# The first norm of the second token half: from a row product on VectorE to matmuls with a diagonal of factors

## The diff under test

Half B's norm is made as half A's is: eight tiles of matmuls, each of five pieces (four of 128 tokens, one of 32), `stage` rows by the diagonal of factors, into a pair of PSUM banks. They are issued inside steps 4 and 5, before products 1, 3, 5 and 7, four tiles to a step. A fourth ring with one place (banks 2 and 3) holds them, so each tile waits until VectorE has released the one before. ScalarE takes the high part out of PSUM with the gain, VectorE the low part, also from PSUM. The matmuls of ones, the copies of the factors into `rs`, and VectorE's product with them go. The convolution steps of half A in steps 3 to 6 become 8, 3, 3, 8 (they were 10, 10, 2, 2), and the last step takes what is left. The memory of the last 32 token rows is placed elsewhere. What ScalarE does at step 7 in the usual place is the sigmoid that stood inside the norm's loop.

```diff
-        want = (0, 0, 8, 10, 10, 2, 2)[s] if s < 7 else 8
+        want = (0, 0, 8, 8, 3, 3, 8)[s] if s < 7 else 8
...
-        RINGS = [(0, 4), (4, 4), (6, 2)]
+        RINGS = [(0, 4), (4, 4), (6, 2), (2, 2)]
...
-            if key[0] == "xn":
-                eng.wait_ge(h_ready["A"], key[1] + 1)
+            if key[0] in ("xn", "xnB"):
+                eng.wait_ge(h_ready["AB"[key[0] == "xnB"]], key[1] + 1)
...
-            def row_factors():
-
-                b = take(("mean", "mix0B"), "B")
+            def half_b(k):
+
+                b = take(("xnB", k), "B", 3)
                 for t in range(4, 9):
                     pe.wait_ge(diag_b, t - 3)
                     w = P if t < 8 else TS
                     o = ps[:, b, P * (t - 4):P * (t - 3)] if t < 8 else ps[:, b + 1, 0:TS]
-                    ins = nc.tensor.matmul(o, ones_d[0:w, :], diag[0:w, t, 0:w], start=True, stop=True)
+                    ins = nc.tensor.matmul(o, stage[t][0:w, P * k:P * (k + 1)], diag[0:w, t, 0:w], start=True, stop=True)
                 ins.then_inc(pfull[b], 1)
...
-                    if s == 4:
-                        row_factors()
+
+                if s in (4, 5):
+
+                    nxt[0] = s - 4
+
+                def ahead(k, s=s):
+                    if s == 0:
+                        half_a(k + 2)
+                    if s in (4, 5) and k % 2:
+                        half_b(4 * (s - 4) + k // 2)
...
-                if s and SEQ1[s - 1][0] == "g" and s != 7:
+                if s and SEQ1[s - 1][0] == "g":
                     sigmoid(sig)
                     sig += 1
...
-                if s == 5:
-                    key = ("mean", "mix0B")
-                    full(act, key)
-                    b = place[key][0]
-                    nc.scalar.activation(rs[:, 512:N["B"]], ps[:, b + 1, 0:TS], ACT.Copy)
-                    nc.scalar.activation(rs[:, 0:512], ps[:, b, :], ACT.Copy).then_inc(fr(key), 1)
-                if s in (5, 6):
+                if s in (4, 5):
                     taps("A", products_a(s))
-                    for k in range(4 * (s - 5), 4 * (s - 4)):
-                        n_hi_part("mix0B", k)
-                        if (s, k) == (6, 5):
-                            sigmoid(sig)
-                            sig += 1
+                    for k in range(4 * (s - 4), 4 * (s - 3)):
+                        key = ("xnB", k)
+                        full(act, key)
+                        b, gain = place[key][0], col[:, C_MIX[0] + k:C_MIX[0] + k + 1]
+                        nc.scalar.activation(hi_["B"][:, k, 0:512], ps[:, b, :], ACT.Copy, scale=gain)
+                        nc.scalar.activation(hi_["B"][:, k, 512:], ps[:, b + 1, 0:TS], ACT.Copy, scale=gain
+                                             ).then_inc(h_hi["B"], 1)
...
-                if s in (5, 6):
-                    if s == 5:
-                        for q in range(8, 18):
-                            freed(dve, ("xt", q))
-                    norm_parts("mix0B", C_MIX[0], 4 * (s - 5), 4 * (s - 4))
+                if s in (4, 5):
+                    for k in range(4 * (s - 4), 4 * (s - 3)):
+                        dve.wait_ge(h_hi["B"], k + 1)
+                        b, gain = place["xnB", k][0], col[:, C_MIX[0] + k:C_MIX[0] + k + 1]
+                        nc.vector.scalar_tensor_tensor(lo_["B"][:, k, 0:512], ps[:, b, :], gain,
+                                                       f(hi_["B"][:, k, 0:512]), ALU.mult, ALU.subtract)
+                        nc.vector.scalar_tensor_tensor(lo_["B"][:, k, 512:], ps[:, b + 1, 0:TS], gain,
+                                                       f(hi_["B"][:, k, 512:]), ALU.mult, ALU.subtract
+                                                       ).then_inc(h_ready["B"], 1)
```

More of the change, by code:

```diff
@@ L185, in build @@
             diag = sb("diag", [P, 9, P], F32, c)
+            stage8 = sb("stage8", [TS, D], F32, c)
         with ExitStack() as c:
@@ L194, in build @@
         s_ = [sb(f"s{s}", [P, N["B"]]) for s in range(2)]
-        with ExitStack() as c:
-            stage8 = sb("stage8", [TS, D], F32, c)
         with ExitStack() as c:
@@ L343, in _ @@
         def _(pe):
-            user, used, to_free, nxt = [None] * 8, [0] * 8, [0] * 8, [0, 0, 0]
+            user, used, to_free, nxt = [None] * 8, [0] * 8, [0] * 8, [0, 0, 0, 0]
             n_load = [0]
@@ L360, in take @@
                 used[b] += 1
-                to_free[b] += key[0] != "xn"
+                to_free[b] += key[0] not in ("xn", "xnB")
                 place[key] = (b, used[b], h, to_free[b])
@@ L528, in mid @@
                         before_conv.extend(user[4:8])
-                    if s == 4:
-                        row_factors()
+                if s in (4, 5):
[5 more added lines that the diff above has]
+                        half_b(4 * (s - 4) + k // 2)
                 proj(h, (w, h, c), "mix0", n_of[w, c], last=(h == "B" or c < SOLO), mid=mid,
-                     ahead=(lambda k: half_a(k + 2)) if s == 0 else None)
+                     ahead=ahead)
             def channel_mean(k):
@@ L995, in n_hi_part @@
                     full(act, after)
-                act.wait_ge(xn_ready, KD * sum(e[:2] != "ln" and e != "mix0A" for e in EV[:i]) + k + 1)
+                act.wait_ge(xn_ready, KD * sum(e[:2] != "ln" and e not in BY_ROW for e in EV[:i]) + k + 1)
                 nc.scalar.activation(hi_[h][:, k, :], full_[h][:, k, :], ACT.Copy).then_inc(h_hi[h], 1)
@@ L1106, in _ @@
                     act.wait_ge(row_rs, 4)
-                    nc.scalar.activation(rsc[:, 4:9], rsc[:, 4:9], ACT.Copy, scale=float(D)).then_inc(row_rs, 1)
-                    act.wait_ge(row_rs, 5)
                     for t in range(4, 9):
@@ L1536, in x_norm @@
                 if k == 0:
[L1537 to L1540, removed]
+                    dve.wait_ge(rs_ready, i - 1)
                 nc.vector.scalar_tensor_tensor(full_[h][:, k, :], xs(h, k), col[:, gain + k:gain + k + 1],
@@ L1692, in _ @@
                     late_params()
-                if s in (5, 6):
-                    if s == 5:
-                        for q in range(8, 18):
-                            freed(dve, ("xt", q))
-                    norm_parts("mix0B", C_MIX[0], 4 * (s - 5), 4 * (s - 4))
+                if s in (4, 5):
[7 more added lines that the diff above has]
+                                                       ).then_inc(h_ready["B"], 1)
+                if s == 5:
+                    for q in range(8, 18):
+                        freed(dve, ("xt", q))
                 conv("A", *CONV_A[s])
@@ L2146, in _ @@
                 if s == 8:
-                    full(pool, ("xt", 17))
+                    full(pool, ("xnB", KD - 1))
                     pool.wait_ge(row_sq, 9)
```

## The program it belongs to

```python
def rms_norm(x, g):
    xf = x.astype(jnp.float32)
    y = xf * lax.rsqrt(jnp.mean(xf * xf, axis=-1, keepdims=True) + RMS_EPS)
    return (y * g.astype(jnp.float32)).astype(x.dtype)

def conv_glu_in(h, w_pw1, b_pw1):
    u = h @ w_pw1 + b_pw1
    a, gate = jnp.split(u, 2, axis=-1)
    return a * jax.nn.sigmoid(gate)
...
# layer 0
    hp, hs = rms_norm(xp, g_mix[i]), rms_norm(xs, g_mix[i])
    gp = conv_glu_in(hp, w_pw1[j], b_pw1[j])      # 1024 -> 2 x 1024 channels
    gs = conv_glu_in(hs, w_pw1[j], b_pw1[j])
    # causal depthwise convolution of width 31, layer norm, silu, second product,
    # residual; then a SwiGLU block; layer 1 has attention and a SwiGLU block
```

## The kernel as it stood

| | |
|---|---|
| time, median of three | 2221.06 us (2220.89 to 2221.09) |
| profiled execution | 2222.57 us, span 2220.8 us |
| PE busy | 2198.6 us (99%) |
| VectorE (DVE) busy | 1160.3 us (52%) |
| ScalarE (ACT) busy | 1058.6 us (48%) |
| GpSimd (POOL) busy | 1123.5 us (51%) |
| PE's share of the chain that ended last | 92% |

### Its profile

How to read it: one execution, slowest core, us unless ns; L and a number is a source line. 1 busy time by engine, 2 the same in 40 slices (tenths; PEclk the granted TensorE clock), 3 DMA queues, 4 the chain that set the end, 5 groups by cost and what they waited for, 6 DMA issues and landing times.

```text
span 2220.8 us, 34667 instructions
## 1 busy us (share of the span) xinstructions
PE 2198.6 (99%) x13856; PEld 1998.3 (90%) x13856; DVE 1160.3 (52%) x1897; ACT 1058.6 (48%) x1720; POOL 1123.5 (51%) x568
## 2 busy tenths in 40 slices
PE   9899999999999999999999999999999999999999
PEld 7798878888889799999999898888888989999999
DVE  5998788953424555555553455555554152222223
ACT  6556664434435655555552465656565332222222
POOL 3786899975456434333334644433434543343443
PEclk9999999999999999999999999999999999999999
DMA  4111323333333522222222343222222223332222
GB/s 154 48 48 58 90 86 96 96 95 95 95 95 91 114 86 77 77 77 79 75 85 87 90 98 92 80 85 82 81 86 86 86 77 95 105 97 89 92 86 88
DMA packets 313646, 194.15 MB, mean 87 GB/s; under 512 B 40375, under 2 KB 286735, under 8 KB 313487
## 3 DMA queue, kind: packets, MB, share of 16 engines
q1 hardware_dynamic: 311608, 190.83, 28.9%
q10 hardware_dynamic: 1878, 1.11, 0.2%
HBM read 184.39 MB, written 5.10 MB: 85 GB/s over the span
## 4 chain that ended last, share of the span: by engine, by line
PE 92%; DVE 4%; POOL 2%; ACT 1%; issue 1%; DMA 0%; SPq 0%; DVEq 0%; POOLq 0%; ACTq 0%
PE ps L401 63%; PE ps L661 15%; PE ps L668 7%; PE ps L632 1%; PE ps L617 1%; PE ps L435 1%; DVE hB L1541 1%; DVE hBl L1546 1%; PE ps L593 1%; PE ps L592 1%; POOL accp L2119 1%; DVE ps L1649 1%; POOL rs L2098 0%; POOL wlo L2088 0%; PE ps L468 0%
## 5 line engine op out<-in xcount | busy, mean ns | idle before, releaser
L2088 POOL TENSOR_TENSOR wlo<-raw,whi 128x1024 fp32r<-128x1024 f32 x342 | 847.6, 2479 | 1031.6 <-PE ps L401 653.1
L958 ACT ACTIVATE whi<-raw 128x1024 fp32r<-128x1024 f32 x342 | 361.8, 1058 | 599.2 <-PE ps L401 341.6
L401 PE MATMUL ps<-hBh,whi 128*128 128x272 f32 x2112 | 435.2, 290 | 6.0 <-DVE gxA L1608 3.6
L401 PE MATMUL ps<-hBl,whi 128*128 128x272 f32 x2112 | 436.8, 290 | 0.8
L401 PE MATMUL ps<-hAh,whi 128*128 128x512 f32 x1056 | 410.5, 392 | 3.7 <-ACT s L1071 1.6
L401 PE MATMUL ps<-hAl,whi 128*128 128x512 f32 x1056 | 408.1, 390 | 0.2
L1744 DVE TENSOR_TENSOR x<-ps,x 128x512 f32<-128x512 f32 (+1 forms) x368 | 260.0, 707 | 249.2 <-PE ps L668 190.8
L401 PEld LDWEIGHTS ps<-hBh,whi 128*128 128x128 f32 x2112 | 331.8, 190 | 8.6 <-issue 4.1
L401 PEld LDWEIGHTS ps<-hBl,whi 128*128 128x128 f32 x2112 | 330.8, 189 | 2.4 <-DVE hBl L1546 2.4
L401 PE MATMUL ps<-hBh,wlo 128*128 128x272 f32 x2112 | 291.0, 290 | 0.0
L401 PEld LDWEIGHTS ps<-hBh,wlo 128*128 128x128 f32 x2112 | 273.5, 188 | 2.5 <-issue 1.9
(11 more groups left out here) (263 smaller groups left out, 3188.2 us busy)
## 6 DMA issues: line engine op xcount, KB each, us to landing
raw<-in_w_gate_dram SPq DMA_DIRECT2D x88, 512.0 KB, 3.8
raw<-in_w_up_dram SPq DMA_DIRECT2D x88, 512.0 KB, 3.8
raw<-in_w_down_dram SPq DMA_DIRECT2D x88, 512.0 KB, 3.6
raw<-in_w_pw_dram SPq DMA_DIRECT2D x38, 512.0 KB, 3.8
raw<-in_w_qkv_dram SPq DMA_DIRECT2D x32, 256.0 KB, 3.6
raw<-in_w_o_dram SPq DMA_DIRECT2D x64, 128.0 KB, 2.8
stage<-in_x_prompt_dram SPq DMA_DIRECT2D x8, 512.0 KB, 5.4
raw<-in_w_qkv_dram SPq DMA_DIRECT2D x8, 512.0 KB, 3.6
```

What stands on the lines that cost most here:

```text
L401: ins = nc.tensor.matmul(o, wt[n % 2][:, P * k:P * (k + 1)], src[h][:, k, c0:c0 + w], start=start, stop=stop)
L958: nc.scalar.activation(whi[n % 2][:], raw[n % 2][:], ACT.Copy).then_inc(w_hi, 1)
L2088: nc.gpsimd.tensor_tensor(wlo[n % 2][:], raw[n % 2][:], f(whi[n % 2][:]), ALU.subtract).then_inc(w_lo, 1)
```

## A guess before measuring

TensorE was taken to bound the kernel where the change acts; 6.2 us of work plus 9 us of stalls less 8.5 us removed gave about 7 us more: 2227 us, range 2218 to 2233 us.

## On the chip

Change in run time: +0.66%.

The changed kernel took 2236.32 us (median; 2234.38 to 2237.18) against 2221.07 us before: ratio 1.0066, 95% interval 1.0049 to 1.0084. It is 15.25 us slower.

What follows compares the result with a forecast made beforehand.

Steps and rivals of the forecast that it cites:

- What the change removes: Around the first step that reads half B: two gaps and the half clock after the second go, together about 8.5 us.
- The two old gaps: TensorE gaps of 1.73 and 3.62 us around the first step reading half B, from VectorE and ScalarE being late; both go.
- the half clock after the second: Clock at 0.50 from about 88 to 94 us, after the second gap, costing some 3 us; counted as removed.
- The waits: Tiles with one PSUM place wait for the previous high and low parts: about 4.7 us, then five rounds, 9 us in all.
- The second tile: TensorE wants it at about 54.2 us; the low part before it is done near 58.9 us: a stall of about 4.7 us.
- Four later tiles: After the second tile, about 0.9 us of stall was claimed in each of five more rounds.
- The reading of ScalarE's order: ScalarE takes the first high part only after its tap products of step 4, which ended at 57.3 us.
- TensorE's work, forecast 6.2 us: Eight tiles of half B's norm at about 0.9 us, 7.2 us, less about 1 us for matmuls with ones.
- the clock in the new gap: Some of the new stalls at the tiles perhaps followed by a lower clock; no size given.

## Review

### Why the direction was right and the size was wrong

The main cause: the eight tiles of half B's norm go through one place in PSUM, so each waits until ScalarE and VectorE have read the one before. TensorE, which sets the time here, stood waiting for VectorE's low parts for 6.8 us in the profile, and its clock was halved in the longest gap. With two places for the tiles and nothing else changed the kernel took 2226.08 us instead of 2236.12 us: 10.0 us of the 15 us lost. Of the rest, 2.4 us lie in the steps that the change touches: there TensorE's work for the tiles and 1.5 us of waits that are left are more than the old gaps gave back.

The forecast was 6 us slower (2227 us, at most 2233 us; its own sum gives 6.7 us); it came out 15.25 us slower. Term by term, on the stretch from step 4 to step 10 of the first product (the tiles stand in steps 4 and 5, and step 8 is the first that reads half B), which grew from 44.98 to 56.87 us:

- **What the change removes: forecast 8.5 us, measured 8.6 us.** The two old gaps, 1.73 us before step 8 and 3.62 us before step 9, and the half clock after the second are gone: steps 8 and 9 went from 18.74 to 12.02 us and step 7 from 7.32 to 5.44 us. The gaps were put down to VectorE and ScalarE being late with the norm, and they stay away when the new waits are taken out too (steps 8 and 9 took 12.0 us with two places). The change also moved convolution steps, though: in the kernel before, the product of VectorE that ended the gap of 3.62 us stood behind ten of them (80.52 to 87.19 us), and no run tells the two moves apart. A wait of 0.84 us at the start of step 5 went as well (1.1 us counted from the end of the slot before it, with the late product behind it), which the forecast had not counted.
- **The waits: forecast 9 us, measured 8.4 us** from the end of each product's slot to the start of the next tile (7.3 us where the profile prints them). The second tile was forecast to wait 4.7 us, from 54.2 until 58.9 us; it started at 59.34 us, but waited only 3.5 us, because TensorE came to it 1.6 us later than forecast: step 4 started 0.5 us later, the first tile waited 0.7 us (no engine is named for it) and was 0.5 us longer. Four later tiles waited 1.0 to 1.2 us each, where five times 0.9 us were forecast. That the total is so near is partly luck. The reading of ScalarE's order was right: with the two products of step 4 for taps of the convolution moved behind the high parts, the printed gap fell from 3.36 to 1.38 us.
- **The step that failed: TensorE's work, forecast 6.2 us, measured about 10.5 us at full clock.** The forecast took a tile of half A, 0.81 us for four pieces, and put the fifth, of 32 rows, at 0.1 us. It costs about 0.5 us: a tile of five took 1.32 us where nothing held it up, and 1.39 us behind a wait. Eight are 11.0 us, the product behind each is 0.1 us late (0.9 us), and the old matmuls of ones with the factors, which go, take off 1.4 us. The piece has a quarter of the rows, and its size was taken for its price. The kernel before had the same mixed set in its matmuls of ones (ten instructions in 1.32 us from their start to the next product), and that line would have given the price:

```profile
55.42 1.39 PE L458 MATMUL ps<-diag,ones_d 128*128 128x128 f32 x10
56.74 2.12 PE L401 MATMUL ps<-hAh,wlo 128*128 128x512 f32 x8
```

- **A second step that failed: the clock in the new gap, mentioned and put at nothing.** At 1.2 GHz the second tile and its four products took 4.42 us where the first took 2.42 us, and the third tile took 1.96 us. That is 2.6 us over full clock (4.42 less 2.42, and 1.96 less 1.32), part of which covered a wait that would have been there otherwise: with the gap shortened so that the clock stayed up, the stretch was 3.1 us shorter.

The sum: 10.5 + 8.4 + 2.6 - 8.6 - 1.1 = 11.8 us, and the stretch grew by 11.89 us, where 6.7 us were forecast. The other 3.4 us of the 15.25 us lie outside it. In the traces the distance is 12.4 us at step 10 (0.5 us was there at the start of step 4) and 13.1 us after 1242 us, where TensorE waits 0.8 us for VectorE and had waited 0.2 us; this wait is 0.7 to 1.0 us in every edited kernel, and its cause is open. After 1818 us the distance is 11.6 us, because the profiled execution of the kernel before stood at 1.2 GHz for 3.4 us from 1814 us on and that of the changed one did not.

The medians are 3.6 us further apart than these two traces. The mean granted clock, which is on record for each execution, points at the clock: the profiled execution of the kernel before had 0.998, and 27 of the 28 that ran beside the experiments had 0.999; the changed kernel had 0.998 in its profiled execution, and 0.997 or 0.998 in the seven others. A difference of 0.001 is about 4.4 us more at 1.2 GHz, some 2 us of time while TensorE is busy (an estimate from the length of 2221 us). So the executions without a trace lost less to the clock before the change, and as much or more after it. Where they lost it is not on record, and this part stays open.

Cheaper pieces alone do not repair the change: with the fifth piece 128 rows high the kernel took 2235.36 us, though each tile fell from 1.39 to 1.11 us. With two places, later taps and the full-height piece together (the norm of the 32 sample tokens is then not computed) it took 2223.53 us against 2221.46 us before, and the stretch was 1.16 us shorter than before the change. So even without the waits, moving the norm from VectorE to a TensorE that is already the limit buys little: it pays for gaps of 9.7 us with 10.5 us of matmuls.

### What to carry to other kernels

When work moves to the engine that sets the time, price its pieces from the same mix of shapes in the trace, not from the largest piece scaled by size. A buffer with one place makes a loop through three engines wait for every leg of the round; count the round (here 1.5 us of tile, 0.9 us of high part and 1.0 us of low part, 3.4 us from one tile to the next) against TensorE's own work in it (2.4 us of tile and products), and look at what the reading engine has queued ahead of its first read. If a gap may lower the clock, its price belongs in the sum.

### What the runs showed of the hardware

A matmul piece of 32 rows between pieces of 128 rows cost more than one of 128 rows and the same 32 columns: five pieces took 1.39 us with the short one and 1.11 us with all at full height. The groups of PE from 50 to 100 us, first of the changed kernel, then with the full-height piece:

```profile
L457 PE MATMUL ps<-diag,stage 32*128 32x32 f32 x16 | 3.5, 297 | 0.0
```

```profile
L458 PE MATMUL ps<-diag,stage 128*128 128x32 f32 x16 | 2.6, 247 | 0.0
```

The Trainium skill, "TensorEngine Tiling (Array Packing)", section "Tiling Modes", says that changing the tiling mode, and not just the tile, drains TensorE. If the piece of 32 rows ran in a mode of its own, it would by that rule cost a drain on either side. The 0.28 us per tile would agree with that, but no run here shows that the array changed its mode.

The clock fell inside a gap that the profile prints as 3.36 us, and stayed at 1.00 where the same gap was 1.38 us. It also fell far behind the change, in the kernel before, with no gap printed over 0.60 us: TensorE had been busy for 8.70 us of the ten before 1814 us, its idle time lying in small pieces between matmuls, and then stood at 1.2 GHz for 3.4 us. The changed kernel, busy for 8.61 us in the same place, kept 1.00. Windows of the kernel before, then of the changed one:

```profile
1804.00:1814.00 10.00, 8.70 (x52) 6.78 (x51) 10.00 (x14) 2.27 (x3) 2.96 (x1) 1.00 0.36 105
1814.00:1818.00 4.00, 3.91 (x18) 3.66 (x19) 0.45 (x1) 2.54 (x3) 1.44 (x1) 0.57 0.01 4
```

```profile
1818.00:1828.00 10.00, 8.61 (x52) 6.65 (x51) 9.54 (x12) 1.61 (x2) 2.97 (x1) 1.00 0.35 102
1828.00:1832.00 4.00, 4.00 (x34) 4.00 (x34) 0.00 (x0) 2.97 (x3) 2.40 (x1) 1.00 0.00 0
```

Here the distance between the two traces fell from 13.1 to 11.6 us. So such a stretch, which comes in one execution and not in another, is worth 1.5 us, as much as some of the effects studied here.
